# Order of the sixteen weight products of a gate or up tile: alternating, or high part first

## The chip, the cores and the metric

The program runs on one core of one Trainium2 chip. The metric is the device time of one execution in microseconds; three executions of the kernel before gave 1318.21, 1320.26 and 1314.53 us, the median is 1318.21 us. One of the executions was taken with the hardware profiler, and all durations below come from that one.

## The reference

The reference chains two transformer blocks over 256 tokens of width 1024 (two layers, then one more), in single precision. What matters here is the feed-forward part, which runs five times:

```python
def swiglu(h, w_gate, w_up, w_down):
    return (jax.nn.silu(h @ w_gate) * (h @ w_up)) @ w_down
# first block: twice in each of two layers; second block: once
x = x + 0.5 * swiglu(h, ffn1_w_gate[layer], ffn1_w_up[layer], ffn1_w_down[layer])
h = h + (jax.nn.silu(hn @ w_gate[l]) * (hn @ w_up[l])) @ w_down[l]
```

`h` is 256 x 1024, `w_gate` and `w_up` are 1024 x 2816, `w_down` is 2816 x 1024. Between the feed-forward parts stand attention layers of three kinds, which the change leaves alone.

## The kernel before

TensorE takes its operands in a rounded form of single precision (fp32r). To keep full precision the kernel splits each operand into a high part (the rounded value) and a low part (what rounding left), and adds three products: high by high, high weight by low activation, low weight by high activation.

Weights pass through a ring of six slots (`RING = 6`) in blocks of 128 x 1024 elements, 405 blocks in all. SyncE loads a block into `w_raw`. ScalarE writes `w_hi` (`split_hi`, L884 to L889) and raises `hi_done`; before it overwrites a slot it waits on `block_used`, which TensorE raises after the block's last product. VectorE writes `w_lo = w_raw - w_hi` (`split_lo`, L1328 to L1332), which waits on `hi_done` and raises `lo_done`. SyncE waits on `lo_done` before it loads over a slot's raw weights.

A feed-forward part has 22 tiles of 128 hidden columns. For each tile `gate_up` (L1951 to L1969) makes the gate block (w = 0) and the up block (w = 1) into one PSUM bank each, `gu[:, b, w]`, two tile buffers in turn (b). For a block it runs over the eight slices k of 128 rows of the weight. Each slice has two products: the high weight with a moving operand of 512 columns (`act_t[:, k, 0:512]`, high activations beside low ones), and the low weight with 256 columns (the high activations alone). So a block is 16 products, 8 of 512 columns and 8 of 256, each with a weight load of its own, all added up in one bank: the columns 256 to 511 hold the high weight by low activation term, and are added to the others afterwards by ScalarE's `copy_half` (L948 to L951) and VectorE's `add_half` (L1451 to L1454). Both wait for the block through `block_used`.

The order inside a block is high 0, low 0, high 1, low 1 and so on, with slice 7 turned round (low 7, high 7), so that the last product is one that writes the whole bank.

The first tile of a feed-forward part is made by another function, `first_tile` (L1932 to L1949), which the change leaves alone; the other 21 tiles of each of the five parts go through `gate_up`: 105 tiles, 210 blocks, 1680 products of each kind. Between two tiles TensorE makes the down product of an earlier tile: `cols_block` (L1971 to L1981, 24 products of 256 columns) in the first four parts, `rows_block` (L2047 to L2057, 12 products of 512 columns) in the last. 18 of the 21 tiles of a part run in a hardware loop (`pe.Fori`), where the wait values are computed in a register.

The second tile of each part calls `between` (`rstd_to_row`, L2078 to L2086) in its gate block, ahead of the last four products: it waits for the row norms and makes four small products, which ScalarE copies (`row_copied`), and the first down product waits for that copy.

Of the kernel before, what the change touches and what calls it, by code (L numbers as in the profile page):

```python
# [21 lines left out]
P = 128  # L22
D = 1024
SEQ = 256
TT = SEQ // P
KT = D // P
# [257 lines left out]
def build(nc, a, out):  # L284

    ctx = ExitStack()
    with ctx:
        def sb(name, shape, dt=F32):
            return ctx.enter_context(nc.sbuf_tensor("sb_" + name, shape, dt))

        def sem(name):
            return ctx.enter_context(nc.semaphore(name))
# [3 lines left out]
        w_hi = sb("w_hi", [P, RING, BLK], F32R)  # L296
        w_lo = sb("w_lo", [P, RING, BLK], F32R)

        act_t = sb("act_t", [P, KT, 2 * SEQ], F32R)
# [35 lines left out]
        gu = ctx.enter_context(nc.psum_tensor("gu", [P, 2, 2, 512], F32))  # L335
# [85 lines left out]
        hi_done, lo_done, block_used = sem("hi_done"), sem("lo_done"), sem("block_used")  # L421
# [1478 lines left out]
        def _(pe):  # L1900
# [50 lines left out]
            def gate_up(n, slot, tile, b, between=None):  # L1951

                for w in range(2):
                    s = (slot + w) % RING
                    pe.wait_ge(lo_done, n + w + 1)
                    if not isinstance(tile, int) or tile >= 2:

                        pe.wait_ge(gu_summed, tile * 2 + (w - 3))
                    for k in range(KT):
                        if between and (w, k) == (0, KT - 2):  # L1960
                            between()
                        cols = slice(k * P, (k + 1) * P)
                        parts = [(w_hi, 2 * SEQ), (w_lo, SEQ)]
                        if k == KT - 1:
                            parts.reverse()
                        for i, (part, width) in enumerate(parts):
                            ins = nc.tensor.matmul(gu[:, b, w, 0:width], part[:, s, cols], act_t[:, k, 0:width],  # L1967
                                                   start=(k == 0 and i == 0), stop=(k == KT - 1 and i == 1))
                    ins.then_inc(block_used, 1)  # L1969

            def cols_block(n, slot, rhs_hi, rhs_lo, first):  # L1971
# [95 lines left out]
            def ffn(n0, tile0, j):  # L2067
# [20 lines left out]
                if j == 0:  # L2088
                    other_gains()
                    pe.wait_ge(ones_set, 1)  # L2090
                column_sums(j)
                gate_up(n0 + 2, n0 + 2, tile0 + 1, 1, rstd_to_row)

                pe.wait_ge(row_copied, tile0 // FT + 1)
                if rows:
                    add_x()
                down(n0 + 4, n0 + 4, tile0, 0, first=True)
                gate_up(n0 + 5, n0 + 5, tile0 + 2, 0)
                down(n0 + 7, n0 + 7, tile0 + 1, 1)
                with pe.Fori(1, FT // 2 - 2) as i:  # L2100
                    n, tile = i * 6 + (n0 + 2), i * 2 + tile0
                    gate_up(n, n0 + 2, tile + 1, 1)
                    down(n + 2, n0 + 4, tile, 0)
                    gate_up(n + 3, n0 + 5, tile + 2, 0)
                    down(n + 5, n0 + 7, tile + 1, 1)
# [592 lines left out]
```

## Time and profile before

| | |
|---|---|
| median of three executions | 1318.21 us |
| the profiled execution, its own time | 1314.5 us |
| its span, from the first instruction to the last | 1312.7 us |
| TensorE, matmuls: busy, share of the span | 1287.1 us, 98% |
| TensorE, weight loads: busy, share of the span | 1145.5 us, 87% |
| VectorE, busy | 993.2 us, 76% |
| ScalarE, busy | 732.8 us, 56% |
| mean granted TensorE clock | 0.995 |

The profile's page gives busy times by engine, a strip of the span in 40 slices, the chain of work that ended last, and the costliest groups of instructions. The length of a matmul in it runs from its start until its results are out and overlaps the next one's; what a product costs in a stream is the distance from its start to the start of the next. For that one reads the timeline, where neighbours of one kind are merged into one row with their count.

### The profile page before, as it was taken

How to read it: one execution, taken by the hardware profiler on the slowest of the kernel's cores; microseconds unless marked ns; L12 is line 12 of the kernel's file. 1: busy time of each engine (PE TensorE's matmuls, PEld its weight loads, DVE VectorE, ACT ScalarE, POOL GpSimd, SP SyncE). 2: the span in 40 equal slices, each digit the busy share in tenths (PEclk: the TensorE clock that was granted, in tenths of full speed). 3: DMA queues.
4: the chain of work that ended last, by engine and by line, in shares of the span. 5: the costliest groups of instructions: out<-in, count | busy, mean ns of one | idle time of the engine just before them, and what ended most of it. 6: DMA issues, size and time to landing. Idle time of an engine off the chain costs nothing.

```text
span 1312.7 us, 24508 instructions
## 1 busy us (share of the span) xinstructions
PE 1287.1 (98%) x8567; PEld 1145.5 (87%) x8567; DVE 993.2 (76%) x1842; ACT 732.8 (56%) x1324; POOL 130.2 (10%) x201
## 2 busy tenths in 40 slices
PE   6999999999999999999999999999999999999997
PEld 6999998789999999999989899999988858888886
DVE  6888777968777788777776759777776566877774
ACT  5555555766555556555564646555565544555553
POOL 2421002310000000000011202000004400000000
PEclk8999999999999999999999999999999999999999
DMA  9998655626666647666659537666648302666650
GB/s 257 280 263 263 191 183 150 156 86 193 205 186 185 189 145 225 192 188 186 185 160 242 177 116 228 206 184 186 186 125 218 112 29 80 193 192 185 184 174 32
DMA packets 295469, 233.59 MB, mean 178 GB/s; under 512 B 13164, under 2 KB 270516, under 8 KB 295408
## 3 DMA queue, kind: packets, MB, share of 16 engines
q1 hardware_dynamic: 288432, 214.07, 55.4%
q0 software_dynamic: 6688, 18.60, 5.7%
q8 instruction: 39, 0.64, 0.2%
q14 instruction: 22, 0.18, 0.0%
q10 hardware_dynamic: 288, 0.10, 0.0%
HBM read 229.79 MB, written 7.55 MB: 181 GB/s over the span
## 4 chain that ended last, share of the span: by engine, by line
PE 94%; DVE 3%; ACT 2%; issue 1%; DMA 0%; POOL 0%; ACTq 0%; POOLq 0%; DVEq 0%
PE gu L1967 44%; PE y L1979 16%; PE y L2055 4%; PE gu L2343 4%; PE y L2021 3%; PE gu L1946 2%; PE gu L2168 2%; PE y L2002 2%; PE gu L2002 2%; PE gu L2137 2%; PE gu L2457 1%; PE y L2381 1%; PE gu L2358 1%; PE y L2370 1%; PE gu L2196 1%; DVE sb_w_lo L1331 1%
## 5 line engine op out<-in xcount | busy, mean ns | idle before, releaser
L1967 PE MATMUL gu<-sb_act_t,sb_w_hi 128*128 128x512 f32 x1680 | 587.9, 394 | 0.0
L1331 DVE TENSOR_TENSOR sb_w_lo<-sb_w_raw,sb_w_hi 128x1024 fp32r<-128x1024 f32 (+1 forms) x405 | 494.5, 1225 | 92.7 <-ACT sb_w_hi L889 86.4
L889 ACT ACTIVATE sb_w_hi<-sb_w_raw 128x1024 fp32r<-128x1024 f32 (+1 forms) x405 | 423.9, 1052 | 65.3 <-PE y L1979 29.3
L1967 PE MATMUL gu<-sb_act_t,sb_w_lo 128*128 128x256 f32 x1680 | 434.7, 279 | 0.0
L1967 PEld LDWEIGHTS gu<-sb_act_t,sb_w_hi 128*128 128x128 f32 x1680 | 307.4, 188 | 55.3
L1967 PEld LDWEIGHTS gu<-sb_act_t,sb_w_lo 128*128 128x128 f32 x1680 | 316.2, 188 | 14.9
L1979 PE MATMUL y<-sb_hid_t,sb_w_hi 128*128 128x256 f32 x1216 | 218.5, 280 | 0.0
L951 ACT ACTIVATE sb_work<-gu 128x256 f32<-128x256 f32 x220 | 83.7, 381 | 240.7 <-PE gu L1967 232.7
L1979 PEld LDWEIGHTS y<-sb_hid_t,sb_w_hi 128*128 128x128 f32 x1216 | 190.7, 188 | 3.5
L1979 PE MATMUL y<-sb_hid_t,sb_w_lo 128*128 128x256 f32 x608 | 170.2, 280 | 0.0
L1454 DVE TENSOR_TENSOR sb_work<-gu,sb_work 128x256 f32<-128x256 f32 x220 | 92.7, 423 | 96.5 <-ACT sb_work L951 96.5
L1979 PEld LDWEIGHTS y<-sb_hid_t,sb_w_lo 128*128 128x128 f32 x608 | 114.1, 188 | 0.0
L1458 DVE TENSOR_TENSOR sb_work<-sb_work 128x256 f32<-128x256 f32 x220 | 93.2, 425 | 8.3 <-ACT sb_work L971 1.1
L963 ACT ACTIVATE sb_hid_t<-sb_work 128x256 fp32r<-128x256 f32 x110 | 46.1, 419 | 88.6 <-DVE sb_work L1469 85.0
L632 POOL TENSOR_TENSOR sb_small<-sb_small 128x2 f32<-128x2 f32 (+3 forms) x16 | 19.4, 1211 | 561.0 <-DVE sb_small L1415 555.6
L1469 DVE SCALAR_TENSOR_TENSOR sb_work<-sb_work 128x256 f32<-128x256 f32 x110 | 50.4, 458 | 13.6 <-DVE sb_work L1458 4.4
L956 ACT ACTIVATE sb_work<-sb_work 128x256 f32<-128x256 f32 x110 | 46.0, 418 | 25.6 <-DVE sb_work L1458 25.4
L1463 DVE SCALAR_TENSOR_TENSOR sb_work<-sb_work 128x256 f32<-128x256 f32 x110 | 50.0, 455 | 3.2 <-ACT sb_work L956 2.4
L1042 ACT ACTIVATE sb_prob_t<-y 128x512 f32<-128x512 f32 (+1 forms) x42 | 23.1, 586 | 51.4 <-PE y L2370 33.5
L1028 ACT ACTIVATE sb_prob<-sb_prob,sb_small 128x256 f32<-128x256 f32 (+1 forms) x88 | 42.0, 482 | 17.0 <-DVE sb_small L1738 10.4
L1475 DVE TENSOR_TENSOR sb_hid_t<-sb_work,sb_hid_t 128x256 fp32r<-128x256 f32 x110 | 46.5, 423 | 5.3 <-ACT sb_hid_t L963 5.3
L2343 PE MATMUL gu<-sb_act_t,sb_w_hi 128*128 128x256 f32 x256 | 47.6, 287 | 0.0
(334 smaller groups left out, 1667.6 us busy)
## 6 DMA issues: line engine op xcount, KB each, us to landing
sb_w_raw<-in_ffn_w_gate SPq DMA_DIRECT2D x88, 512.0 KB, 3.9
sb_w_raw<-in_ffn_w_up SPq DMA_DIRECT2D x88, 512.0 KB, 3.9
sb_w_raw<-in_ffn_w_down SPq DMA_DIRECT2D x88, 512.0 KB, 3.7
sb_w_raw<-in_odd_w_qkv SPq DMA_DIRECT2D x24, 512.0 KB, 5.1
sb_w_raw<-in_w_gate SPq DMA_DIRECT2D x22, 512.0 KB, 3.9
sb_w_raw<-in_w_up SPq DMA_DIRECT2D x22, 512.0 KB, 3.9
sb_w_raw<-in_w_down SPq DMA_DIRECT2D x22, 512.0 KB, 3.7
sb_w_raw<-in_even_w_in SPq DMA_DIRECT2D x12, 512.0 KB, 3.8
```

What stands on the lines that cost most here:

```text
L889: nc.scalar.activation(w_hi[:, slot, 0:w], w_raw[:, slot, 0:w], ACT.Copy).then_inc(hi_done, 1)
L951: nc.scalar.activation(halves[:, b, w, :], gu[:, b, w, SEQ:2 * SEQ], ACT.Copy).then_inc(half_copied, 1)
L1331: nc.vector.tensor_tensor(w_lo[:, slot, 0:w], w_raw[:, slot, 0:w], w_hi[:, slot, 0:w].bitcast(F32), ALU.subtract).then_inc(lo_done, 1)
L1454: nc.vector.tensor_tensor(sums[:, b, w, :], gu[:, b, w, 0:SEQ], halves[:, b, w, :], ALU.add).then_inc(gu_summed, 1)
L1458: nc.vector.tensor_tensor(sums[:, b, w, :], sums[:, b, w, :], rstd_row, ALU.mult).then_inc(scaled, 1)
L1463: nc.vector.scalar_tensor_tensor(out=gated[:, b, :], in0=tanhs[:, b, :], scalar=1.0, in1=sums[:, b, 0, :], op0=ALU.add, op1=ALU.mult).then ...
L1469: nc.vector.scalar_tensor_tensor(out=hidden[:, b, :], in0=gated[:, b, :], scalar=0.5, in1=sums[:, b, 1, :], op0=ALU.mult, op1=ALU.mult).th ...
L1967: ins = nc.tensor.matmul(gu[:, b, w, 0:width], part[:, s, cols], act_t[:, k, 0:width], start=(k == 0 and i == 0), stop=(k == KT - 1 and i ...
L1979: ins = nc.tensor.matmul(y[:, b, c * SEQ:(c + 1) * SEQ], part[:, s, cols], rhs, start=(first and c == 0 and i == 0), stop=False, skip_grou ...
L2002: ins = nc.tensor.matmul(mixed(kind, b)[:, c * SEQ:(c + 1) * SEQ], part[:, s, cols], rhs, start=(at == 0 and c == 0 and i == 0), stop=Fals ...
L2055: ins = nc.tensor.matmul(y[:, 2 * t + h, :], lhs[:, tok], part[:, s, h * 512:(h + 1) * 512], start=False, stop=False, skip_group_check=True)
L2343: ins = nc.tensor.matmul(gu[:, c % 2, 1, 0:SEQ], part[:, s, cols], rhs, start=(k == 0 and i == 0), stop=(k == KT - 1 and i == 2))
```

## The change

In a gate or up block the high-weight products of slices 0 to 6 come first, then the eight low-weight ones, and the high-weight product of slice 7 last. The block's first wait is on `hi_done` in place of `lo_done`; the wait on `lo_done` stands behind the seventh product. The place of `between` is still ahead of the last four products. Nothing else is changed; the products and their number are the same.

```diff
                 for w in range(2):
                     s = (slot + w) % RING
-                    pe.wait_ge(lo_done, n + w + 1)
+                    pe.wait_ge(hi_done, n + w + 1)
                     if not isinstance(tile, int) or tile >= 2:
 
                         pe.wait_ge(gu_summed, tile * 2 + (w - 3))
-                    for k in range(KT):
-                        if between and (w, k) == (0, KT - 2):
+                    products = [(w_hi, 2 * SEQ, k) for k in range(KT - 1)]
+                    products += [(w_lo, SEQ, k) for k in range(KT)] + [(w_hi, 2 * SEQ, KT - 1)]
+                    for i, (part, width, k) in enumerate(products):
+                        if between and (w, i) == (0, 2 * KT - 4):
                             between()
-                        cols = slice(k * P, (k + 1) * P)
-                        parts = [(w_hi, 2 * SEQ), (w_lo, SEQ)]
-                        if k == KT - 1:
-                            parts.reverse()
-                        for i, (part, width) in enumerate(parts):
-                            ins = nc.tensor.matmul(gu[:, b, w, 0:width], part[:, s, cols], act_t[:, k, 0:width],
-                                                   start=(k == 0 and i == 0), stop=(k == KT - 1 and i == 1))
+                        if i == KT - 1:
+                            pe.wait_ge(lo_done, n + w + 1)
+                        ins = nc.tensor.matmul(gu[:, b, w, 0:width], part[:, s, k * P:(k + 1) * P], act_t[:, k, 0:width],
+                                               start=(i == 0), stop=(i == 2 * KT - 1))
                     ins.then_inc(block_used, 1)
```

## Rows read from the trace of the kernel before

**Rows 1.** The page, parts 1 and 2: busy time by engine; granted clock in 40 slices.
```profile
PE 1287.1 (98%) x8567; PEld 1145.5 (87%) x8567; DVE 993.2 (76%) x1842; ACT 732.8 (56%) x1324; POOL 130.2 (10%) x201
PEclk8999999999999999999999999999999999999999
```
**Rows 2.** The page, part 4: the chain that ended last, by engine.
```profile
PE 94%; DVE 3%; ACT 2%; issue 1%; DMA 0%; POOL 0%; ACTq 0%; POOLq 0%; DVEq 0%
```
**Rows 3.** The page, part 5: count, busy us, mean ns, idle before.
```profile
L1967 PE MATMUL gu<-sb_act_t,sb_w_hi 128*128 128x512 f32 x1680 | 587.9, 394 | 0.0
...
L1967 PE MATMUL gu<-sb_act_t,sb_w_lo 128*128 128x256 f32 x1680 | 434.7, 279 | 0.0
...
L1967 PEld LDWEIGHTS gu<-sb_act_t,sb_w_lo 128*128 128x128 f32 x1680 | 316.2, 188 | 14.9
```
**Rows 4.** TensorE's waits, longest first: total us, times, longest.
```profile
PE gu L1905 <- DMA sb_const<-in_const: 6.4, 1, 6.4
PE gu L1946 <- DVE sb_act_t L1372: 4.0, 1, 4.0
```
**Rows 5.** Line 1967 alone: nothing stands under what it waited for.
```profile
its engine sat idle before it (us, times) until:
who waited for it (us, times):
```
**Rows 6.** Timeline of TensorE, one tile and a down block: start, length, instruction.
```profile
91.14 0.39 PE L1967 MATMUL gu<-sb_act_t,sb_w_hi 128*128 128x512 f32 x1
91.38 0.27 PE L1967 MATMUL gu<-sb_act_t,sb_w_lo 128*128 128x256 f32 x1
91.49 0.40 PE L1967 MATMUL gu<-sb_act_t,sb_w_hi 128*128 128x512 f32 x1
...
93.45 0.39 PE L1967 MATMUL gu<-sb_act_t,sb_w_lo 128*128 128x256 f32 x2
93.68 0.63 PE L1967 MATMUL gu<-sb_act_t,sb_w_hi 128*128 128x512 f32 x2
94.15 0.28 PE L1967 MATMUL gu<-sb_act_t,sb_w_lo 128*128 128x256 f32 x1
...
96.71 0.40 PE L1979 MATMUL y<-sb_hid_t,sb_w_hi 128*128 128x256 f32 x2
...
99.54 0.39 PE L1967 MATMUL gu<-sb_act_t,sb_w_hi 128*128 128x512 f32 x1
```
**Rows 7.** The same stretch, weight loads: the two around the block boundary.
```profile
93.57 0.30 PEld L1967 LDWEIGHTS gu<-sb_act_t,sb_w_hi 128*128 128x128 f32 x2
```
**Rows 8.** The chain in order of time: start, length, two neighbouring tiles.
```profile
32.48 5.64 PE gu L1967 x32
...
40.95 5.56 PE gu L1967 x32
```
**Rows 9.** Timeline, third tile of the third part: VectorE, then TensorE.
```profile
499.01 2.36 DVE L1331 TENSOR_TENSOR sb_w_lo<-sb_w_raw,sb_w_hi 128x1024 fp32r<-128x1024 f32 x2 [0.53 <-ACT sb_w_hi L889]
...
504.08 0.63 PE L1967 MATMUL gu<-sb_act_t,sb_w_hi 128*128 128x512 f32 x2
```
**Rows 10.** TensorE's queue: register steps of the waits at line 1955.
```profile
L1955 PEldq ALU_OP  x120: 32/32/42, 40.6 to 1267.8; - x120
```
**Rows 11.** ScalarE in the same part: the copy that the first down product awaits.
```profile
495.36 0.39 ACT L971 ACTIVATE sb_work<-y 128x256 f32<-128x256 f32 x1 [2.10 <-PE y L2083]
```
**Rows 12.** Timeline of TensorE: chains of 512-column products elsewhere, starts of both ends.
```profile
672.33 0.39 PE L2137 MATMUL gu<-sb_w_hi,sb_act_t 128*128 128x512 f32 x1
...
675.98 0.39 PE L2137 MATMUL gu<-sb_w_lo,sb_act_t 128*128 128x512 f32 x1
...
1139.80 0.63 PE L2055 MATMUL y<-sb_w_lo,sb_hid_t 128*128 128x512 f32 x2
...
1142.13 0.39 PE L1967 MATMUL gu<-sb_act_t,sb_w_hi 128*128 128x512 f32 x1
```

## The prediction

> **What bounds the kernel now.** I read the page first. TensorE's matmuls are busy for 98% of the span, with the granted clock at its upper level, 2.4 GHz, in all but the first slice [rows 1], and the chain that ended last lies on TensorE for 94% [rows 2]. So a change moves the end only if TensorE waits less, or if a stream of products runs faster or slower. Second, the costliest groups: the products of the changed line are the largest two groups of the kernel, 1680 of each width, with no idle time before a matmul [rows 3]. Their listed lengths overlap, so they are no cost; the timeline is. Third, the waits: all of TensorE's long ones are at other lines, and the list starts with 6.4 us for the constants at the start [rows 4]; asked for line 1967 alone, the trace names nothing that it waited for [rows 5]. Fourth, the timeline of one tile [rows 6]: the tile starts at 91.14, the down block behind it at 96.71 and the next tile at 99.54. That is 5.57 us for 32 products, or 0.348 us for a pair of one high and one low product. The chain of waits has the same tile form as 5.56 us, 347.5 ns for a pair, and beside it a longer form of 5.64 us [rows 8]. I counted 12 long ones among the 105 tiles: the third tile of the first three parts, and every other tile in the loop of the last part. The kernel is a stream of products that never stops at this line, and only its rhythm can be changed.
>
> **The change part by part.**
>
> *The wait for the low part, moved behind seven products.* This could only bring what the wait costs now, and that is nothing [rows 3 to 5]. The low parts are early, too. The closest case that I found inside the parts is the up block of the third tile in the third part: VectorE makes two low parts in 499.01 to 501.37, of which this block needs the earlier, and its first product is the second of the two that start at 504.08, so it starts at about 504.3 [rows 9]. At least 2.9 us are in hand, although in the present order a low product comes second. In the new order the first low product is asked for 7 x 0.23 = 1.6 us later still. Gain: 0.
>
> *One wait more in each of 210 blocks.* A block now begins with two waits; it will have three, and in the loop the new value needs a register step of 32 ns on TensorE's queue [rows 10]. Behind the new wait stand the eight low products and the last high one, and behind these ScalarE's and VectorE's work on the block. What such waits cost where they stand now can be seen at the block boundary, with two of them: the last high product of the gate block and the first of the up block start at 93.68, the next low one at 94.15, so each takes 235 ns [rows 6], where a high product followed by a low one takes 0.23 to 0.24. The weight load behind the boundary is the second of the two in 93.57 to 93.87, so it starts at 93.69, as soon as the matmul before it has started [rows 7]: the waits do not hold the load back. I take 0 for the new wait. From above I bound it by 5 ns a block, or 210 x 5 = 1 us, the whole excess at the boundary; from below by 0, since a wait that is added gives nothing back.
>
> *The order.* Products and weight loads keep their number; who follows whom changes. In each block six high products that were followed by a low one are followed by a high one, and seven low products (before: one) are followed by a low one. The trace has few such neighbours, so I bound both chains.
> High after high, 512 columns: 235 ns at the block boundary [rows 6]; 16 products of the odd attention's projection from 672.33 to 675.98, 228 ns each; ten of the last part's down block from 1139.80 to 1142.13, 233 ns each [rows 12]. A high product followed by a low one takes about 231 ns now (0.35 us less the 0.115 us of the low one). The bounds are 228 and 235. The boundary is nearest in kind (the same weights and activations), but has waits in it; I take 232.5.
> Low after low, 256 columns: two of them from 93.45 to 93.68, 115 ns each; the 24 of the down block in 96.71 to 99.54, 118 ns each [rows 6], the longest chain of this width. The bounds are 115 and 118. I take 117, nearer to the chain.
> The pair then costs 232.5 + 117 = 349.5 ns where it costs 347.5 ns now, and 1680 x 2 = **+3.4 us**. From below: 228 + 115 = 343, 1680 x (-4.5) = -7.6 us. From above: 235 + 118 = 353, 1680 x 5.5 = +9.2 us, and with the wait's bound +10.2 us.
>
> The rhythm depends on more than the width: the same 32 products take 5.56 or 5.64 us with the same granted clock [rows 1, 8]. If the new order always fell into the short form, the 12 long tiles would give 12 x 0.08 = 1.0 us back; always into the long form, the other 93 would cost 7.4 us. Both lie inside the bounds.
>
> [...]
>
> *What the move takes past it.* `between` stays ahead of the last four products of the gate block, with seven high and five low before it instead of six and six: it comes 0.12 us later, and what follows it up to the block's end gets 0.12 us shorter. In the third part ScalarE has made the copy at 495.75 [rows 11], and the down block that asks for it follows a tile that ends 2.8 us before the next tile at 501.5: some 2.9 us in hand, nothing lost; without this cover it would be 0.12 us in each of five parts. The block's end, which frees the slot and the PSUM half, keeps its place after the sixteenth product. ScalarE's copies and splits and VectorE's follow it as before, and both engines are idle for a quarter or more of the span [rows 1]. No DMA is moved, and nothing on SyncE's or GpSimd's queue.
>
> **Sum.** The profiled execution took 1314.5 us (span 1312.7 and 1.8 around it), so the same execution would take 1317.9. It was the fastest of three; the median is 3.7 us above it, and I expect the median of after at 1318.2 + 3.4 = 1321.6, given as 1321. What this kernel's measurements can tell from no change is about 0.5%, 6.6 us; the forecast is half of that.
>
> **The rivals.**
>
> *A slow rhythm (slower).* Chains of one width settle at the upper bounds, or in a form longer than the one that the trace shows for one tile in nine. Place: inside the blocks. It costs 7.4 us if every tile takes the long form and 10.2 us at the bounds above: 1326 to 1328 on the median. It decides once a pair costs over 3.9 ns more (6.6 us over 1680). For it: high before high took 235 ns, the down chain 118 ns, and one sequence of products has two lengths. Against: the low pair of the block itself took 115 ns, and the long form follows what stands before the tile, not the order within.
>
> *The new wait holds back the load (slower).* If the load behind the wait in mid-stream could not start under the seventh high product, its 188 ns [rows 3] would stand open in each block: 210 x 0.188 = 39 us, 1357 us. Against it stands the load at the block boundary, behind a wait too, that starts at once [rows 7].
>
> *A fast rhythm (faster).* Chains at their lower bounds, 228 and 115 ns: -7.6 us, 1310 to 1311. For it: 512-column products run at 228 ns in the projection. Against: those load activations and stream weights, the other way about.
>
> *The change does not do what it says.* A hidden wait for the low part goes, and the blocks start earlier. The rows show none; a trace that misses small stalls would leave at most the 14.9 us that the low loads stood idle [rows 3]: 1303 us, and most of that is the load's pause after a long product.
>
> **How the numbers follow.** Forecast, within 0.5%: 0.66. Slow rhythm: 0.17. Load held back: 0.05. Fast rhythm beyond 0.5%: 0.09. Hidden wait: 0.03. Faster is 0.09 + 0.03 = 0.12, slower 0.17 + 0.05 = 0.22, the same 0.66. The range takes in both rhythms on the median: 1318.2 - 7.6 = 1310.6 and 1318.2 + 10.2 = 1328.4, with 2 us for the spread of a median of three on either side: 1309 to 1330. It leaves out the load held back, the hidden wait and the ends of the rhythms.
>
> **What would show it.** In the profile of after: seven high products, then eight low ones and a high one at the changed line, with no wait of TensorE there. The tile form of 5.56 us should read 5.57 to 5.62 us, with high products about 232 ns apart and low ones 117 ns. Loads should go on starting with the matmul before them, the eighth of a block too. The prediction is wrong if a gap opens at the first low product, if the tile form reads under 5.50 or over 5.65, or if time moves at lines that the change does not touch.

## The result and the profile after

| | before | after |
|---|---|---|
| median of seven executions each (of before, the three known and four more) | 1316.53 us | 1322.78 us |
| lowest and highest of these | 1314.53, 1320.26 | 1316.56, 1324.15 |
| profiled execution (span) | 1314.5 (1312.7) us | 1316.56 (1314.8) us |
| mean granted TensorE clock of that execution | 0.995 | 0.996 |

The ratio of after to before is 1.0041, with a 95% interval of 1.0022 to 1.006. It was forecast as no change within 0.5%, +3.4 us at 1321 us; the ratio of the seven runs says +5.4 us (their two medians lie 6.25 us apart), and the two profiled executions differ by 2.1 us. Which of these is the change is the question of the experiments.

First the page of after: the engines' busy times, the chain by engine, and the groups of the changed line, which is L1966 here.

```profile
PE 1289.2 (98%) x8567; PEld 1149.5 (87%) x8567; DVE 991.6 (75%) x1842; ACT 732.8 (56%) x1324; POOL 130.4 (10%) x201
...
PE 94%; DVE 3%; ACT 2%; issue 1%; DMA 0%; POOL 0%; ACTq 0%; POOLq 0%; DVEq 0%
...
L1966 PE MATMUL gu<-sb_act_t,sb_w_hi 128*128 128x512 f32 x1680 | 437.7, 393 | 0.0
...
L1966 PE MATMUL gu<-sb_act_t,sb_w_lo 128*128 128x256 f32 x1680 | 235.4, 282 | 0.0
```

TensorE still never waits at the line (idle 0.0 us, as in [rows 3]), and the chain lies on it for 94% as in [rows 2]. The busy times of the two groups fell from 587.9 and 434.7 us to 437.7 and 235.4 us. That is no gain: a group's busy time counts overlapping neighbours once, and neighbours of one group now stand side by side. The means, 393 and 282 ns, hardly moved, and neither is the cost of a product.

The timeline does show the cost. Here is one tile of after, the counterpart of [rows 6]: start, length, instruction.

```profile
90.63 1.78 PE L1966 MATMUL gu<-sb_act_t,sb_w_hi 128*128 128x512 f32 x7
92.25 1.11 PE L1966 MATMUL gu<-sb_act_t,sb_w_lo 128*128 128x256 f32 x8
93.20 2.00 PE L1966 MATMUL gu<-sb_act_t,sb_w_hi 128*128 128x512 f32 x8
95.04 1.11 PE L1966 MATMUL gu<-sb_act_t,sb_w_lo 128*128 128x256 f32 x8
95.99 0.40 PE L1966 MATMUL gu<-sb_act_t,sb_w_hi 128*128 128x512 f32 x1
96.23 0.40 PE L1978 MATMUL y<-sb_hid_t,sb_w_hi 128*128 128x256 f32 x2
...
99.05 0.62 PE L1966 MATMUL gu<-sb_act_t,sb_w_hi 128*128 128x512 f32 x2
```

From start to start: seven high products in 1.62 us, 231 ns each; eight low ones in 0.95 us, 119 ns each; eight high ones (the last of the gate block, seven of the up block) in 1.84 us, 230 ns each. Nothing opens at 92.25, where the wait for the low part now stands. The weight loads of the low products agree:

```profile
92.02 1.13 PEld L1966 LDWEIGHTS gu<-sb_act_t,sb_w_lo 128*128 128x128 f32 x8
```

The first one, behind the new wait, starts at 92.02, one high product (0.23 us) ahead of the matmul that uses it, so it starts together with the matmul before, as the loads did [rows 7]. In the chain in order of time (start, length, what), one stretch of the first part and one of the last:

```profile
90.79 5.59 PE gu L1966 x32
96.39 2.83 PE y L1978 x24
...
1136.56 5.59 PE gu L1966 x32
1142.15 2.80 PE y L2054 x12
1144.95 5.58 PE gu L1966 x32
1150.53 2.80 PE y L2054 x12
1153.32 5.57 PE gu L1966 x32
```

A tile takes 5.59 us in the first four parts, where it took 5.56 [rows 8], and 5.57 to 5.58 in the last, where 5.56 and 5.64 took turns. The same stretch of the last part in the trace of before reads:

```profile
1142.29 5.64 PE gu L1967 x32
...
1150.73 5.56 PE gu L1967 x32
```

The long form of before is gone. From the starts of the products I measured both traces stretch by stretch. From the start of a part's fourth tile to the start of its last one (18 tiles): 148.25 us before and 148.73 after in each of the first four parts, +0.49; 148.46 and 147.92 in the last part, -0.54. All other tiles of the five parts together, down blocks included: -0.2. **The change itself is worth 4 x 0.49 - 0.54 - 0.2 = +1.2 us in the trace, 0.1%** (+1.1 without the parts' first tiles, which the change leaves alone).

The other 0.9 us between the profiled executions lie where nothing was changed: the start (-0.7 us; from 13 to 20.5 us the granted clock was 0.54 in the execution of before and 1.00 in that of after) and the stretch of attention that follows the first part (+1.57 us). In that stretch the windows of 200 to 220 us (length, busy time by engine, granted clock, DMA share, GB/s) read, first before, then after:

```profile
200.00:220.00 20.00, 19.46 (x164) 18.50 (x163) 18.45 (x43) 14.04 (x27) 2.79 (x3) 1.00 0.42 121
```
```profile
200.00:220.00 20.00, 19.43 (x151) 18.48 (x150) 18.34 (x42) 12.85 (x25) 4.65 (x4) 0.91 0.40 112
```

The granted clock was 1.00 in one execution and 0.91 in the other, that is, some of that stretch ran at 1.2 GHz in place of 2.4. The timeline of after shows what TensorE did before it fell, and that products went on at half the pace:

```profile
205.88 1.06 PE L2638 MATMUL y<-sb_qt 32*10 32x512 f32 x4
206.87 0.67 PE L2645 MATMUL y<-sb_const,sb_mwork 16*128 16x16 f32 x8
208.11 1.05 PE L1928 MATMUL y<-sb_ones,sb_work 128*128 128x1 f32 x8 [0.57 <-DVE sb_work L1403]
...
210.44 0.41 PE L2426 MATMUL gu<-sb_w_lo,sb_act_t 128*128 128x256 f32 x1
210.65 0.63 PE L2426 MATMUL gu<-sb_w_hi,sb_act_t 128*128 128x256 f32 x2
211.08 0.41 PE L2426 MATMUL gu<-sb_w_lo,sb_act_t 128*128 128x256 f32 x1
```

Three small groups with a gap, and then 256-column products 0.21 us apart. The same three groups stand in the execution of before, without the fall. Whether this is chance or goes with the change cannot be read from two traces. Later ones tell more: `e3_waits` below, which has the order of before, reads 0.91 in the same window,

```profile
200.00:220.00 20.00, 19.44 (x151) 18.48 (x150) 18.19 (x43) 13.26 (x25) 2.65 (x3) 0.91 0.38 110
```

and the changed kernel reads 0.91 in one repeat (`e1_again`) and 1.00 in the other (`e9_again`). So the fall comes with either order, and the changed kernel also runs without it.

### The profile page after: what moved, and what is told of

It reads as the page before. It is cut to its first block, busy times and chain, and to the rows that moved or that the text cites. A ratio compares the mean times of both kernels' runs of the same rounds, so it can differ in the third digit from the quotient of the medians.

```text
span 1314.8 us, 24508 instructions
## 1 busy us (share of the span) xinstructions
PE 1289.2 (98%) x8567; PEld 1149.5 (87%) x8567; DVE 991.6 (75%) x1842; ACT 732.8 (56%) x1324; POOL 130.4 (10%) x201
## 4 chain that ended last, share of the span: by engine, by line
PE 94%; DVE 3%; ACT 2%; issue 1%; DMA 0%; POOL 0%; ACTq 0%; POOLq 0%; DVEq 0%
PE gu L1966 44%; PE y L1978 16%; PE y L2054 4%; PE gu L2342 4%; PE y L2020 3%; PE gu L1946 2%; PE gu L2167 2%; PE y L2001 2%; PE gu L2001 2%; PE gu L2136 2%; PE gu L2456 1%; PE y L2380 1%; PE gu L2357 1%; PE y L2369 1%; PE gu L2195 1%; PE gu L2426 1%
## 5 line engine op out<-in xcount | busy, mean ns | idle before, releaser
L1966 PE MATMUL gu<-sb_act_t,sb_w_hi 128*128 128x512 f32 x1680 | 437.7, 393 | 0.0
L1966 PEld LDWEIGHTS gu<-sb_act_t,sb_w_hi 128*128 128x128 f32 x1680 | 303.2, 189 | 51.7
L1966 PEld LDWEIGHTS gu<-sb_act_t,sb_w_lo 128*128 128x128 f32 x1680 | 229.4, 190 | 16.8
L1966 PE MATMUL gu<-sb_act_t,sb_w_lo 128*128 128x256 f32 x1680 | 235.4, 282 | 0.0
L1469 DVE SCALAR_TENSOR_TENSOR sb_work<-sb_work 128x256 f32<-128x256 f32 x110 | 46.8, 425 | 13.6 <-DVE sb_work L1458 4.4
L1475 DVE TENSOR_TENSOR sb_hid_t<-sb_work,sb_hid_t 128x256 fp32r<-128x256 f32 x110 | 50.3, 457 | 5.3 <-ACT sb_hid_t L963 5.3
L1463 DVE SCALAR_TENSOR_TENSOR sb_work<-sb_work 128x256 f32<-128x256 f32 x110 | 46.2, 420 | 3.2 <-ACT sb_work L956 2.6
```

The source lines that it names most:

```text
L1469: nc.vector.scalar_tensor_tensor(out=hidden[:, b, :], in0=gated[:, b, :], scalar=0.5, in1=sums[:, b, 1, :], op0=ALU.mult, op1=ALU.mult).th ...
L1475: nc.vector.tensor_tensor(hid_t[:, h, 1, :], hidden[:, b, :], hid_t[:, h, 0, :].bitcast(F32), ALU.subtract).then_inc(hidden_split, 1)
L1966: ins = nc.tensor.matmul(gu[:, b, w, 0:width], part[:, s, k * P:(k + 1) * P], act_t[:, k, 0:width], start=(i == 0), stop=(i == 2 * KT - 1))
```

## The experiments

Three theories were set against each other. **Order**: the sequence of widths alone changes the distances of the products. **Wait**: the added wait in mid-stream does. **Clock**: the new order brings more stretches at half clock, and these make the larger part of the 1.0041. A fourth question came with them: what a distance is made of.

### The changed kernel twice more, against the same kernel before

No edit. First with 12 executions beside 29 of before:

> The changed kernel itself, timed again beside the kernel before. Theory 'order': the rhythm of the products alone makes the difference; the tile form in the chain is 5.59 us as in the first profile of after, against 5.56 before; that is worth about 1.2 us of the whole (four loops of +0.49 us, one of -0.54 us, and the odd tiles), ratio 1.001. Theory 'clock': the rest of the 1.004 that was measured comes from stretches at half clock which the new order brings more of: ratio again 1.003 to 1.006, mean granted clock 0.990 to 0.995 over the runs against 0.995 to 0.997 for the kernel before. Theory 'chance of clock': half-clock stretches fall as often in either kernel, and the ratio comes out nearer 1.001.

Measured: 1320.19 us against 1318.26, ratio 1.0011 (0.9997 to 1.0024). The mean granted clock averages 0.9932 over the 12 runs and 0.9941 over the 29, with single runs from 0.992 to 0.996 and from 0.990 to 0.998. Then once more, 12 executions beside 17 of before:

> The changed kernel a third time. The tiles of its traces are worth +1.2 us, 0.1%. Theory 'rhythm alone': ratio 1.000 to 1.002, with the 1.0041 of the first seven runs a draw of things that both kernels share (stretches at half clock in the attention stages, late weights in the first part). Theory 'order draws more half clock': 1.003 to 1.006 again, and mean granted clocks at least 0.001 below those of the kernel before in the same call.

Measured: 1317.49 us against 1316.27, ratio 1.0012 (0.9995 to 1.0029); clocks 0.9938 and 0.9943. Both ratios agree with the +1.2 us that the tiles show. Their intervals overlap the first one's (1.0022 to 1.006) only at its lower end, and both include 1.000. The clocks differ by 0.0005 to 0.0009, less than single runs of one kernel do. By the stretch above, where 20 us at 0.09 less clock (0.0014 of the whole execution's mean) took 1.57 us more, such a difference would be worth some 0.6 to 1.0 us, an estimate. So "clock" is not shown, and as a part of the difference it is not excluded. The trace of the last repeat has another thing of this sort. TensorE's waits (total us, times, longest):

```profile
PE y L1978 <- DVE sb_hid_t L1475: 1.2, 1, 1.2
```

and ScalarE's, in the window of 60 to 82 us:

```profile
ACT sb_w_hi L889 <- DMA sb_w_raw<-in_ffn_w_gate: 4.8, 2, 3.7
```

Once, at some 72 us in the first part, a weight block came late; ScalarE could not split it, its queue stood for up to 3.7 us, the hidden values behind it came late, and TensorE waited 1.2 us at the down block. The same stall is in traces of other orders below (1.2 us in `e3_waits`, which has the order of before, 2.8 us in `e6_one_chain`), so it comes with either order; in the first traces of before and after it is absent. Single runs of the kernel before alone lie between 1314 and 1323 us.

### The order alone

```diff
...
-                    pe.wait_ge(hi_done, n + w + 1)
+                    pe.wait_ge(lo_done, n + w + 1)
...
-                        if i == KT - 1:
-                            pe.wait_ge(lo_done, n + w + 1)
...
```

> The new order alone: the block waits for lo_done at its start as before, and the wait in mid-stream is gone. Theory 'order': tile form 5.59 us, seven low products of 120 ns after the first, time as e1_again within 0.1%. Theory 'wait': the wait in mid-stream breaks the rhythm and costs some 17 ns a block; without it the tile form is back to 5.56 us and the ratio to 1.000. Theory 'clock': mean granted clock as in e1_again.

Measured: 1317.85 us, ratio 0.9998 (0.9985 to 1.0011), and the chain in order of time:

```profile
90.83 5.59 PE gu L1964 x32
96.42 2.83 PE y L1976 x24
```

The tile is that of after. Its clocks average 0.9942 over 12 runs, with the new order and no less than the 0.9941 of before: another point against "clock". The ratio is not that of `e1_again` within 0.1%, as I had expected; 12 runs do not resolve 0.1%, the tile does. By the median times alone the kernel with the wait in mid-stream (1320.19) is 2.3 us slower than this one without it, and no tile shows where; the next run speaks against the wait as the cause.

### The waits alone

```diff
...
-                    products = [(w_hi, 2 * SEQ, k) for k in range(KT - 1)]
-                    products += [(w_lo, SEQ, k) for k in range(KT)] + [(w_hi, 2 * SEQ, KT - 1)]
+                    products = [p for k in range(KT - 1) for p in ((w_hi, 2 * SEQ, k), (w_lo, SEQ, k))]
+                    products += [(w_lo, SEQ, KT - 1), (w_hi, 2 * SEQ, KT - 1)]
...
-                        if i == KT - 1:
+                        if i == 1:
                             pe.wait_ge(lo_done, n + w + 1)
```

> The new waits alone: high and low products alternate as before, but a block starts on hi_done and the wait for lo_done stands behind its first product. Theory 'order': tile form 5.56 us (5.55 to 5.57), ratio 1.000 within 0.1%. Theory 'wait': 5.59 us or more, ratio 1.001 to 1.004. Theory 'clock': the granted clock goes with the order, so as in the kernel before.

Measured: 1316.84 us, ratio 0.9991 (0.9977 to 1.0005), and

```profile
92.97 5.56 PE gu L1966 x32
98.53 2.83 PE y L1978 x24
```

The tile of before, and with the added wait the time lies under that of the kernel before. With the order alone 5.59, with the waits alone 5.56: **the whole difference in the tile is the order, and the wait costs nothing there.**

### Other orders: one long chain, and two by two

Both of these kernels wait for `lo_done` at the block's start, as before, and have no wait in mid-stream.

```diff
...
+                    high = [(w_hi, 2 * SEQ, k) for k in range(KT)]
+                    low = [(w_lo, SEQ, k) for k in range(KT)]
+                    products = high + low if w else high[:1] + low + high[1:]
...
```

> A version of the order with fewer changes of width: gate block high 0, low 0 to 7, high 1 to 7; up block high 0 to 7, low 0 to 7, so that fifteen high products follow each other across the block boundary and the last low ones run into the down block's 256-column products. Theory 'settling': a chain pays 13.3 ns a product once it has settled, and a high chain needs six products after a change of width, some 29 ns in all; the tile takes 230 + 952 (eight low) + 1609 (seven high that settle) + 1814 (eight settled) + 952 = 5557 ns, below the 5594 of after and about the 5561 of before. Theory 'neighbour': each distance hangs on the width of the next product alone (231 high-high, 227 high-low, 119 low-low, 120 low-high, the means of after); the tile takes 5597 ns. Ratio to the kernel before 1.000 within 0.1% either way.

Measured: 1316.04 us, ratio 0.9995 (0.9978 to 1.0011). The tile, from the timeline:

```profile
94.14 0.40 PE L1965 MATMUL gu<-sb_act_t,sb_w_hi 128*128 128x512 f32 x1
94.38 1.10 PE L1965 MATMUL gu<-sb_act_t,sb_w_lo 128*128 128x256 f32 x8
95.32 3.59 PE L1965 MATMUL gu<-sb_act_t,sb_w_hi 128*128 128x512 f32 x15
98.75 1.11 PE L1965 MATMUL gu<-sb_act_t,sb_w_lo 128*128 128x256 f32 x8
99.70 0.40 PE L1977 MATMUL y<-sb_hid_t,sb_w_hi 128*128 128x256 f32 x2
```

94.14 to 99.70 is 5.56 us, as "settling" has it (5.557), not 5.60. Fifteen high products take 3.43 us, 229 ns each, against 231 and 230 in the chains of seven and eight. Two of the terms missed, in opposite directions: the single high product took 0.24 us (230 ns expected), and the eight low ones behind it 0.94 us (952 ns expected); by the single starts they wander between 112 and 120 ns. Two by two:

```diff
...
+                    products = [(part, width, k + c) for k in range(0, KT, 2) for part, width in ((w_hi, 2 * SEQ), (w_lo, SEQ)) for c in range(2)]
+                    products[-3:] = products[-2:] + products[-3:-2]
...
```

> The order two high, two low, two high and so on. Theory 'settling': no chain gets to settle; by the first two distances after a change of width in after (low 113 and 119, high 233 and 236) two pairs take 701 ns and the tile 5.61 us. Theory 'neighbour': by the means of after, 8 x (231 + 227 + 119.2 + 120) = 5.58 us.

Measured, in the chain in order of time:

```profile
90.37 5.61 PE gu L1964 x32
```

5.61 us, nearer to "settling" than to "neighbour" (5.58). But only the sum agrees: the single distances of this tile, 112 to 124 ns for low and 224 to 238 ns for high products, are not the four that went into it. So the four orders have tiles of 5.56 (alternating), 5.59 (seven and eight), 5.61 (two by two) and 5.56 us (one long chain). A product's distance does not hang on the next one's width alone, as "neighbour" has it; it hangs on how long its chain of one width already is and on what stood before, since the alternating order of before has tiles of 5.56 and 5.64 us with the same chains.

### What a distance is made of

The stream without its low products:

```diff
...
-                    products = [(w_hi, 2 * SEQ, k) for k in range(KT - 1)]
-                    products += [(w_lo, SEQ, k) for k in range(KT)] + [(w_hi, 2 * SEQ, KT - 1)]
+                    products = [(w_hi, 2 * SEQ, k) for k in range(KT)]
...
```

Its blocks, too, wait for `lo_done` at their start alone.

> The changed kernel without the low-weight products, so that a tile is one chain of sixteen products of 512 columns; the low weight by high activation sums are left out. Theory 'settling': 230, 231, 236, 228, 233, 231 and then 227 ns for the ten others, right across the block boundary with its waits; the tile takes 3.66 us where the other engines keep up, and TensorE may start to wait for VectorE between tiles, since its busy time of before, 993 us, is near what would be left for TensorE. Theory 'boundary': the waits between gate and up block disturb the chain, and the first high products of the up block take 233 to 236 ns again, as they do in after behind a low chain.

Measured on a tile at 90 us, and its last eight products cut out by a narrower window:

```profile
89.98 3.83 PE L1963 MATMUL gu<-sb_act_t,sb_w_hi 128*128 128x512 f32 x16
...
93.64 0.40 PE L1975 MATMUL y<-sb_hid_t,sb_w_hi 128*128 128x256 f32 x2
```
```profile
91.83 1.98 PE L1963 MATMUL gu<-sb_act_t,sb_w_hi 128*128 128x512 f32 x8
```

3.66 us in all, as expected. The last eight take 93.64 - 91.83 = 1.81 us, 226 ns each, and the eight before 1.85 us, 231 each. By the single starts the first seven take 241, 224, 231, 235, 229, 232 and 231 ns, the others 226 or 227. The block boundary with its waits falls between the two halves and disturbs nothing. (As expected too, other tiles of this kernel wait for VectorE, which is busy for 84% of its span.) The low chain of after settles in the same way, from 92.60 to 93.20, its last five products:

```profile
92.60 0.76 PE L1966 MATMUL gu<-sb_act_t,sb_w_lo 128*128 128x256 f32 x5
93.20 0.40 PE L1966 MATMUL gu<-sb_act_t,sb_w_hi 128*128 128x512 f32 x1
```

0.60 us for five, 120 ns each. In the last part the high chain of the gate block stands behind the 512-column products of the down block and settles sooner: 228, 233, 230, then 226 or 227 ns by the single starts, and the tile there takes 5.57 to 5.58 us in place of 5.59.

Not every chain of one width settles so. The projection of before [rows 12] does, by the single starts at 226 to 227 ns from its eighth product on. But the twelve 512-column products of the last part's down block, 2.80 us above, are 231 and 236 ns apart in turn to their end in the trace of after, and the 24 of 256 columns, 2.83 us above, run at 118 ns. What makes a chain settle is open.

The two settled distances, 226.7 and 120.0 ns by the single starts, differ by 106.7 ns for 256 columns, which is one column in each cycle at the granted 2.4 GHz. Of that rate 512 and 256 columns take 213.3 and 106.7 ns, and a settled product of either width pays 13.3 ns more. Is that the weight load?

```diff
...
+                        c = P if i in (0, 2 * KT - 1) else P // 2
+                        ins = nc.tensor.matmul(gu[0:c, b, w, 0:width], part[:, s, k * P:k * P + c], act_t[:, k, 0:width],
...
```

> The changed kernel with 64 in place of 128 stationary columns in 14 of a block's 16 products (all but the first and the last), so that half of their output rows are left out; moving columns as in after. It asks what the distance of 120 ns of the low chain and 227 ns of the settled high chain is made of: 106.7 and 213.3 ns of columns at 2.4 GHz and some 13.3 ns more, whatever the width. Theory 'load': the weight load takes read slots from the moving operand, one for every four of its 128 columns, 32 in all; with half a load the chains settle at 113.3 and 220 ns, and the tile falls by some 28 x 6.7 = 0.19 us to 5.40 us. Theory 'fixed price': a product pays 13.3 ns for itself whatever it loads; the chains stay at 120 and 227 ns and the tile at 5.59 us.

Measured: the tile 5.54 us, not 5.40. The low chain's last three products and the high one behind them:

```profile
96.66 0.51 PE L1967 MATMUL gu<-sb_act_t,sb_w_lo 128*64 128x256 f32 x3
97.00 0.40 PE L1967 MATMUL gu<-sb_act_t,sb_w_hi 128*128 128x512 f32 x1
```

0.34 us for three, 113 ns each: the low chain did fall by 7 ns, as the load theory has it. The high ones did not; their seven took 1.62 us, as in after. The edit halves two things at once, the columns that are loaded and the rows that come out, and no run here tells them apart; "load" below stands for both. Two runs pursued that. A quarter of the load, in every product of the loop's tiles:

```diff
...
+                        c = P if isinstance(tile, int) else 32
+                        ins = nc.tensor.matmul(gu[0:c, b, w, 0:width], part[:, s, k * P:k * P + c], act_t[:, k, 0:width],
...
```

> The changed kernel with 32 stationary columns in every product of the loop's tiles; three quarters of the rows of the loop's tiles are left out. The low chain settled at 120.0 ns with 128 columns and 113.3 ns with 64. Theory 'one column of time for four columns of load': 106.7 + 3.3 = 110.0 ns. Theory 'a floor below half': 113 ns again, or the 2.5 ns that a matmul would cost at least.

```profile
101.06 0.62 PE L1967 MATMUL gu<-sb_act_t,sb_w_lo 128*32 128x256 f32 x4
101.52 0.39 PE L1967 MATMUL gu<-sb_act_t,sb_w_hi 128*32 128x512 f32 x1
```

0.46 us for four, 115 ns by these rounded starts and 113 to 114 by the single ones: no less than with half a load, so the price is not a share of the load's columns. The high products of this tile do not settle either (226 to 235 ns). And half loads in a long high chain, the same edit with 64 in `e8_high_only`:

```diff
...
+                        c = P if isinstance(tile, int) else 64
+                        ins = nc.tensor.matmul(gu[0:c, b, w, 0:width], part[:, s, k * P:k * P + c], act_t[:, k, 0:width],
...
```

> High products only, as in e8_high_only, and in the loop's tiles every product with 64 stationary columns; the low products and half of the rows of the loop's tiles are left out. With half loads e4's high chain had not settled within seven products (224 to 236 ns), so the price of a load beside 512 columns is open. Theory 'load takes slots': the chain of sixteen settles at 213.3 + 6.7 = 220 ns, as it settled at 226.7 with full loads. Theory 'wide products hide part of it otherwise': it stays at 226 to 231 ns on the mean whatever the load's size.

```profile
116.73 2.46 PE L1964 MATMUL gu<-sb_act_t,sb_w_hi 128*64 128x512 f32 x10
119.03 0.40 PE L1976 MATMUL y<-sb_hid_t,sb_w_hi 128*128 128x256 f32 x2
```

The last ten of the sixteen take 2.30 us, 230 ns each. In the single starts the distances go round in a cycle of six, 224, 227, 234, 230, 236 and 229 ns, and never settle. Smaller loads made the wide chain **dearer** than full ones (226), against the load theory. One more width:

```diff
...
+                        width = width if k == 0 else min(width, 384)
...
```

> The changed kernel with 384 in place of 512 moving columns in the high products of slices 1 to 7; a quarter of the high weight by low activation sums is left out. The half loads brought the low chain from 120.0 to 113.3 ns, so a full load costs its successor's predecessor 32 of its columns' time, 13.3 ns. Theory 'price by load': the price does not depend on the moving width, and a chain of 384 columns settles at 160 + 13.3 = 173.3 ns; the low chain stays at 120 ns. Theory 'price by column': the price is a share of the columns (7 to 8% in the mixed stream of before), and the chain runs at 160 x 1.075 = 172 ns, which only single distances of 168 to 178 ns would tell from the other.

Measured: six high products of 384 columns behind one of 512, from 90.56 to 91.86, and eight of 384 but one from 92.81 to 94.29:

```profile
90.56 1.46 PE L1967 MATMUL gu<-sb_act_t,sb_w_hi 128*128 128x512 f32 x7
91.86 1.11 PE L1967 MATMUL gu<-sb_act_t,sb_w_lo 128*128 128x256 f32 x8
92.81 1.64 PE L1967 MATMUL gu<-sb_act_t,sb_w_hi 128*128 128x384 f32 x8
94.29 1.11 PE L1967 MATMUL gu<-sb_act_t,sb_w_lo 128*128 128x256 f32 x8
```

By the single starts the chain does not settle within its length (169 to 185 ns), and the low chain, 120 ns in after, wanders between 116 and 121. The run does not tell the two theories of its expectation apart; it is inconclusive.

## Why the prediction held, point by point

**Verdict and direction.** No change within 0.5%, a little slower: the ratio of 1.0041 says so, and so do the later 1.0011 and 1.0012.

**The wait for the low part was worth nothing.** Right: no idle time at the line before or after, and the waits alone leave the tile at 5.56 us. **The added wait costs nothing.** Right, by the same run and by the load at 92.02 that starts ahead; the rival of the load held back (1357 us) is out. **`between` and the down block's copy** cost nothing that shows: the second and third tiles of the five parts, with their down blocks, differ by -0.1 us in all.

**The order.** The forecast for a pair was 232.5 + 117 = 349.5 ns. The terms were each off, by the same amount in opposite directions: high products took 230 to 231 ns in their chains, low ones 119. So the tile of the first four parts came out as forecast by luck: 16 x 349.5 = 5.592 us, measured 5.59. The reason behind the terms was wrong in kind. I took each distance to hang on its neighbour's width, and the down block's 118 ns for the nearest row. The runs show chains in the gate and up blocks that settle, at 226 and 120 ns, after five to seven mostly dearer high products or two cheaper low ones.

**The sum.** This is the step that was mis-sized: +3.4 us forecast, +1.2 us in the traces. I took 347.5 ns for the pair of before in all 105 tiles and set the step of 2 ns against 1680 pairs. But 12 tiles of before were in the long form, nine of them in the last part, and I had priced their return at 1.0 us and then left it within the bounds. In the last part a tile took 5.575 us after (16 pairs of 348.4 ns) against a mean of 5.60 before, so the loop there got shorter (-0.54 us). My count of 12 also missed the last tile of each part: by the starts it took 5.64 us before and 5.59 after, which is -0.25 us over the five parts. The other omission is smaller: the down blocks are streams too, and what precedes them changed their rhythm. The 18 tiles of each of the first four parts got longer by 18 x 0.0325 = 0.58 us by themselves, and the stretch with its down blocks by 0.49.

**The fast and the slow rhythm.** Neither came, but both are seen in part: the 226 ns of the fast one in settled chains, the 120 ns of the slow one in the low chain.

**The time.** 1321 us was forecast and 1322.78 measured, but the nearness is partly chance. The 1318.2 that the forecast started from was the median of three, and that of seven is 1316.53. The seven runs of after gave +5.4 us by their ratio, and in the repeats the same kernel gave ratios that amount to +1.4 and +1.6 us. The first comparison holds some 4 us that no tile shows. Half-clock stretches and a late weight block can be worth 1 to 3 us each in a trace, and either kernel has them; that these made the 4 us is likely, not shown.

**A sign of being wrong that came.** The prediction would be wrong, it said, if time moved at lines that the change does not touch. It did: -0.7 us at the start and +1.57 us in the attention stretch. The granted clock differs there (0.54 against 1.00, and 1.00 against 0.91), and `e3_waits` shows the second fall with the order of before, so the sign does not speak against the account of the order. It would have needed the words "at the same clock". Two readings were loose, too, though nothing rests on them: a 9 in the strip of the clock [rows 1] means 0.9 or more, and the trace of before has a short fall past the first slice (0.66 from 1040 to 1045 us); and VectorE, busy for 76%, is idle for a little under a quarter of the span.

**Two rules of the Trainium skill.** The Trainium skill, "TensorE: Matmul & The Clock Gate", section "Wait — 56ns, not 53.3ns?", has warm back-to-back matmuls start their columns over 2.4 GHz plus about 2.5 ns apart, 216 ns for 512 columns and, as an estimate by its formula, 109 ns for 256. With these distances in any order the tile would not have changed. The trace does not agree: the settled chains show 226 and 120 ns, and the order moves the tile from 5.56 to as much as 5.61 us. The Trainium skill, "TensorE: Matmul & The Clock Gate", section "Step-by-step: what each phase is for", says that loading the next weights does not take read bandwidth from the running matmul. No run here measures that bandwidth. With half a load the distance in the low chain did go from 120 to 113 ns; but the quarter load (113 to 114) and the wide chain with half loads (230 in place of 226) do not fit a simple theft of read slots either.

**What stays open**: what the 13.3 ns are, why the gate and up blocks' high chain needs some six products to settle and the last part's down block never does, whether the half loads act by the columns loaded or by the rows that come out, and what made the long form of before.

## What to carry to other kernels

When TensorE never waits, an order of its products is judged by the distances from start to start in the very sequence, not by lengths or group busy times: here four orders of the same 32 products take 5.56 to 5.61 us, a difference of 0.9%. Look whether the stream of before has more than one rhythm, and price each stretch from its own. A wait that was met long before cost nothing in mid-stream here (a tile of 5.56 us with and without it), and moving it bought nothing; and when a comparison of a few runs says more than the traces add up to, run it again before explaining the rest.

## What the hardware showed that was not expected

- In the gate and up blocks equal products in a row settle at their columns at 2.4 GHz plus 13.3 ns (226 to 227 ns for 512 columns, 120 ns for 256), with a full load of 128 columns each. Other chains of one width do not: the last part's down block goes on at 231 and 236 ns in turn, that of the other parts at 118 ns.
- The 512-column chain there needs about six products to settle and pays up to 236 ns meanwhile (three are enough behind the down block of the last part). The low chain of after settles after two; behind a single high product (`e6_one_chain`) it does not within eight, 112 to 120 ns.
- Half the stationary columns, and with them half the output rows, made the 256-column chain cheaper (113 ns) and the 512-column chain dearer (230 ns on the mean, in a cycle of six); a quarter brought nothing more.
- Behind the same short groups of products, at some 205 to 210 us, the granted clock fell in some executions (0.91 over the window of 200 to 220 us) and not in others (1.00), with either order.
